# Encoder layer with a mixture of experts: which engine makes the low part of which weight chunk

**Trace summary.** How to read it: one execution, slowest core, us unless ns; L and a number is a source line. 1 busy time by engine, 2 the same in 40 slices (tenths; PEclk the granted TensorE clock), 3 DMA queues, 4 the chain that set the end, 5 groups by cost and what they waited for, 6 DMA issues and landing times. The chain is left out here.

```text
span 1333.9 us, 19178 instructions
## 1 busy us (share of the span) xinstructions
PE 1262.2 (95%) x7218; PEld 1037.6 (78%) x7219; DVE 703.7 (53%) x891; ACT 621.8 (47%) x845; POOL 350.3 (26%) x306
## 2 busy tenths in 40 slices
PE   8999999999999999999999999598999999989992
PEld 6888867788879888966788878476788888868871
DVE  5233367421476332266522475867854765775456
ACT  4222476522323222367522231766745665775445
POOL 0532000000120332000000120156653756575333
PEclk8999999999999999999999999688999999999996
DMA  6833200024363222200032553479977979898663
GB/s 221 282 121 96 64 1 2 32 95 141 112 253 126 96 95 96 94 1 2 9 113 79 179 168 148 154 247 314 309 263 223 301 240 296 259 347 274 179 203 134
DMA packets 63522, 212.34 MB, mean 159 GB/s; under 512 B 12390, under 2 KB 12902, under 8 KB 62647
## 3 DMA queue, kind: packets, MB, share of 16 engines
q1 hardware_dynamic: 49052, 178.24, 38.8%
q0 software_dynamic: 11808, 24.59, 7.1%
q10 hardware_dynamic: 2592, 8.53, 1.6%
HBM read 199.00 MB, written 34.25 MB: 175 GB/s over the span
## 5 line engine op out<-in xcount | busy, mean ns | idle before, releaser
L1509 DVE TENSOR_TENSOR wlo<-raw,whi 128x2048 fp32r<-128x2048 f32 (+1 forms) x51 | 113.7, 2230 | 175.6 <-ACT whi L1164 175.6
L1490 DVE TENSOR_TENSOR moe_lo<-moe_raw,moe_hi 128x2048 fp32r<-128x2048 f32 x81 | 185.1, 2306 | 32.8 <-ACT moe_hi L1338 32.3
L1338 ACT ACTIVATE moe_hi<-moe_raw 128x2048 fp32r<-128x2048 f32 x96 | 182.6, 1916 | 34.6 <-PE banks L741 20.1
L739 PE MATMUL banks<-xT,whi 128*128 128x512 f32 x448 | 175.8, 392 | 0.0
L740 PE MATMUL banks<-xT,whi 128*128 128x512 f32 x448 | 175.3, 391 | 0.0
L741 PE MATMUL banks<-xT,wlo 128*128 128x512 f32 x448 | 175.3, 391 | 0.0
L609 POOL TENSOR_TENSOR gated<-gated,kqv 128x512 f32<-128x512 f32 x16 | 25.3, 1597 | 489.9 <-DVE kqv L1656 489.9
L739 PE MATMUL banks<-moe_lo,xeh 128*128 128x512 f32 x368 | 146.9, 399 | 5.7 <-issue 4.1
L741 PE MATMUL banks<-moe_hi,xel 128*128 128x512 f32 x368 | 145.2, 395 | 0.0
L740 PE MATMUL banks<-moe_hi,xeh 128*128 128x512 f32 x368 | 145.1, 394 | 0.0
L1164 ACT ACTIVATE whi<-raw 128x2048 fp32r<-128x2048 f32 (+1 forms) x51 | 94.0, 1843 | 90.4 <-PE banks L741 84.8
(11 more groups left out here) (278 smaller groups left out, 2335.5 us busy)
## 6 DMA issues: line engine op xcount, KB each, us to landing
moe_raw<-in_expert_w SPq DMA_DIRECT2D x192, 512.0 KB
raw<-in_front_w SPq DMA_DIRECT2D x104, 512.0 KB, 4.9
toeplitz_rows<-bias_rows POOLq DMA_DIRECT2D x4, 1152.0 KB, 14.3
kqv<-in_x_turned SPq DMA_DIRECT2D x8, 512.0 KB, 7.7
pt<-in_x SPq DMA_DIRECT2D x2, 2048.0 KB, 9.2
x_rows<-pt ACTq DMA_DIRECT2D x8, 512.0 KB, 2.7
token_sums<-pt ACTq DMA_DIRECT2D x8, 512.0 KB, 3.6
moe_raw<-token_sums SPq DMA_DIRECT2D x8, 512.0 KB, 9.6
```

Source lines behind the costliest of these rows:

```text
L739: mm(dst, left[0], right[1], start=first, stop=False)
L1338: A(moe_hi[m % SPLIT_E], moe_raw[m % RAW_E], ACT.Copy).then_inc(e_hi, 1)
L1490: V.tensor_tensor(moe_lo[m % SPLIT_E], moe_raw[m % RAW_E], moe_hi[m % SPLIT_E].bitcast(F32), ALU.subtract).then_inc(lo_sem(m % ECH), 1)
L1509: V.tensor_tensor(view(lo, shape), view(raw[c % 2], shape), view(hi, shape).bitcast(F32), ALU.subtract).then_inc(w_split, 1)
```

**Old kernel.**

| | before |
|---|---|
| time, median of 3 runs | 1331.74 us (1330.62 to 1332.44) |
| profiled execution | 1335.64 us |
| its span | 1333.9 us |
| TensorE busy | 1262.2 us (95%) |
| VectorE busy | 703.7 us (53%) |
| ScalarE busy | 621.8 us (47%) |
| GpSimd busy | 350.3 us (26%) |
| low part of a chunk on VectorE (L1490) | 81 times, mean 2306 ns |
| high part of a chunk on ScalarE (L1338) | 96 times, mean 1916 ns |
| low part of a chunk on GpSimd (L667) | 15 times, mean 4612 ns |

**Task.**

```python
def hierarchical_moe(x, w_rg, b_rg, w_re, b_re, w_ei, w_eo):
    ...
    for e in range(N_EXPERTS):                      # 16 experts, each token goes to 2
        a, u = jnp.split(t @ w_ei[e], 2, axis=-1)   # 1024 -> 2 x 512
        y = y + gate[:, e:e + 1] * ((jax.nn.silu(a) * u) @ w_eo[e]).astype(F32)   # 512 -> 1024
    return y.astype(x.dtype).reshape(b, s, d)
```

**Modification.** GpSimd makes the low part of each expert's second chunk (number 1) in place of the third (number 2). VectorE makes the third chunk's, not in the second's place ahead of the turned product's low part, but behind the last of the next rows' low parts, just ahead of the fourth chunk's. The loader's waits follow by the shared constant, and the final parameters' load keeps waiting for the third chunk.

```diff
-POOL_C = 2
+POOL_C = 1
...
             for a in range(2):
-                c = (ECH - 1, POOL_C)[a]
+                c = (ECH - 1, 2)[a]
                 sp.wait_ge(lo_sem(c), lo_by(last, c))
...
                 gated_half(z, 0)
                 e_split(pair, b * ECH + SPLIT_E)
-                e_split(pair, b * ECH + 1 + SPLIT_E)
                 acts_lo(z, 0)
                 rows_lo(1 - b, z + 1, (0, 1))
                 gated_half(z, 1)
                 rows_lo(1 - b, z + 1, (2,))
                 acts_lo(z, 1)
                 rows_lo(1 - b, z + 1, (3,))
+                e_split(pair, b * ECH + 2 + SPLIT_E)
                 e_split(pair, b * ECH + 3 + SPLIT_E)
                 e_split(pair, b * ECH + 4 + SPLIT_E)
```

**Effect.** About level: a run takes 0.22% more time than it did.

The changed kernel takes 1336.02 us in the median of 20 runs (1331.71 to 1339.39); the kernel before, timed beside it, 1332.81 us (1330.62 to 1337.51). The ratio is 1.0022, with a 95% interval of 1.0013 to 1.0031: slower by about 3 us.

The account below looks back on a forecast made before the run. The prediction took TensorE as the bound where the change acts (busy 31.00 of 31.00 us). 1 to 3 us won and 1 to 3 us lost summed to about nil: 1331.5 us, range 1327.5 to 1336.0 us.

Parts of the forecast that it names:

- 1 to 3 us won: Expert stage, TensorE: the turned product's low part up to 2.3 us earlier saves 1 to 3 of 5.7 us of waits.
- 1 to 3 us lost: One-tile experts: the sixth chunk's later load costs 0.5 to 1.5 us in each of two or three, 1 to 3 us in all.
- counter-case: One-tile experts: DMA queues empty, ScalarE's split and activation 1.5 to 2 us late, about 1337 us; slower by over 0.2%: 0.28.
- forecast: 7: Second chunk's raw buffer: GpSimd ends at 1179.69 us, VectorE ended at 1172.43 us, so the sixth chunk's load is issued 7 us later.
- forecast: 1: Third chunk, moved to VectorE's end of the expert: 1 us later.
- hidden: Sixth chunk's load, issued 7 us later: most of the delay is hidden by transfers already queued, leaving 0.5 to 1.5 us an expert.
- which full experts absorb: Third chunk at VectorE's end of the expert: its 1 us delay is absorbed by full experts.
- already queue there: Transfers around the later load already queue, at DMA share 0.95 and 0.96, so most of its 7 us delay is hidden.

**Why the prediction was wrong.**

It forecast next to no change (1331.5 us, 1327.5 to 1336.0 us): 1 to 3 us won on TensorE's waits for the turned product's low part, 1 to 3 us lost on raw weight buffers that come free later. The kernel got slower by 0.22%, 1332.81 to 1336.02 us, just beyond the range, through the mechanism that the prediction had named as its counter-case (late loads, a late split and a late activation: about 1337 us).

**The main cause: raw weight buffers that come free later.** The change frees the second chunk's raw buffer when GpSimd has made its low part (1177.85 us in one expert), not when VectorE has, ahead of the turned product (1172.43 us before), and moves the third chunk's to VectorE's end. The loads into these buffers are the next expert's sixth chunk and the first chunk two experts on. In experts with one token tile that follow each other they are needed at once; issued late, they land late. ScalarE's waits for weights rose from 13.4 to 25.3 us over the expert stage, its activation stands behind them, and TensorE's waits for the gated product rose from 1.9 to 11.6 us. (2.7 us of that rise came with the earlier turned product alone, without loss.) Holding back one of the two loads in the kernel before made it slower by itself, with who makes which low part, and each engine's order, left as they were (the edits only add waits): 1345.3 us (1.0093) for the sixth chunk and 1341.18 us (1.0064) for the first, some 3 to 4 us of which the edits add at the first expert. Changing VectorE's order with the buffers freed within 1 us of before left the time as it was, 1331.52 us (0.9996, 0.9987 to 1.0006). With half of the weight bytes the two experts that lost 2.42 and 2.58 us lost 0.01 and 0.31 us, and the whole kernel 1.6 us.

**What was right.** TensorE's 5.7 us of waits for the turned product's low part did go (0.2 us), and the gated product, which follows ScalarE's activation, did cap what that was worth. The buffers came free about as late as forecast: counted from the start of the expert's output rows, the second chunk's 7.1 us later (forecast: 7) and the third's 1.8 us later (forecast: 1).

**"1 to 3 us won" was too much.** With the order of VectorE changed alone, so that the turned product's low part came first, its waits fell from 5.7 to 1.1 us and the gated product's rose from 1.9 to 4.6 us; the kernel was 0.04% faster, which the interval doesn't tell from nothing. The profile had it: the gated product came 1.8 us behind the turned one, so a turned product 2.3 us earlier would mostly meet the next wait.

**"1 to 3 us lost" was too little.** The prediction gave the later load 0.5 to 1.5 us in each of two or three experts. In the profiled executions two experts lost 2.42 and 2.58 us (21.28 to 23.70 us, 20.35 to 22.93 us), and the other one-tile experts next to nothing. The second of these figures is the less clean one, as it stands right behind an expert in which TensorE of the kernel before happened to stand still 1.9 us longer. In the first of them only 0.71 us is longer waiting; about 1.7 us is TensorE's clock, granted at 0.93 over this expert where it was 1.00, after a wait of 3.20 us. The prediction had no term for that.

**The step that failed** is the price of the late releases: 0.5 to 1.5 us an expert for the second chunk's buffer, "hidden" for the most part by queued transfers, and nothing for the third's, 1 us later, "which full experts absorb". Experts with two tiles do absorb it (35.5 us from first product to first product on TensorE, in both kernels). In those with one it frees the buffer of the load that ScalarE waits for last: there the first chunk two experts on was split 6.88 us after the output rows began, where it had been 4.74 us. With GpSimd's chunk given back to VectorE, so that the second's buffer came free early and the third's as late as in the changed kernel, it was 5.50 us: both late loads have a part there, where the prediction had weighed only one. That kernel took 1337.01 us, no less than the changed one, though VectorE had 2.3 us more of work in each expert.

Its argument that transfers "already queue there" was a reason for fear, not for calm: from 1172 to 1184 us the transfers carried 3.58 MB where they had carried 4.29 MB, and at a share of 0.95 and 0.96 there was little room to make that good. That the room decides is argued; what the runs show is that with half of the bytes, at a share of 0.62 to 0.69 from 1140 to 1220 us, these experts lost next to nothing.

That the second chunk's buffer alone is to blame isn't so, since the third's alone, late in the kernel before, cost some 4 us beside the first expert's, held back more than by the change (2.7 us for 1.8 us). Freeing the second's earlier in the changed kernel, ahead of a gather, gave nothing back (1336.89 us), but the later gather may have eaten it. How the loss divides between the two isn't settled.

**What to carry to other kernels.**

When work moves to another engine or another place in an engine's order, look first at what it releases, not at what it delays: here TensorE waited for no chunk's low part in the changed kernel, and yet both moves freed a load's buffer too late. Where the DMA share is near 1 over a stretch, take every later release in it for a loss until shown otherwise, and read its size from the load that is waited for last, not only from the one that was moved. An engine's wait that is ended by one producer is worth only the distance to the next producer's end.

**What the runs showed of the hardware.**

Where low parts on VectorE and GpSimd met (both read two operands from SBUF), the later one was held up. With VectorE's put where GpSimd's was running, it took 5.31 us in place of 2.28 and ended 2.16 us after GpSimd's end at 1180.84 us. The other way round, a GpSimd low part that started at 1007.42 us, while VectorE's ran from 1006.16 to 1008.44, took 5.50 us in place of 4.6. The Trainium skill, "SBUF — State Buffer", section "Who interferes with whom", says that a VectorE instruction with two SBUF inputs contends with a GpSimd one that reads SBUF, and that the order of issue decides which of the two is blocked; the traces agree. The loss doesn't need it: with GpSimd making no low part at all the kernel still took 1337.01 us.

In the changed kernel, after a gap of 3.20 us that ended at 1190.48 us, TensorE's granted clock was 0.63 in the following 4 us and a matmul took 0.63 us, not 0.39 (half rate, 1.2 of 2.4 GHz, for most of it). After a gap of 3.22 us that ended at 947.25 us it stayed at 1.00, and after one of only 2.14 us that ended at 914.99 us it was 0.57 in the following 4 us. So the length of a gap alone doesn't tell whether it costs clock, and the same wait can cost TensorE more in one place than in another. From run to run the time goes with the mean granted clock: the changed kernel took 1331.71 to 1332.34 us in three runs at 0.978 and 1336.22 to 1339.39 us in four at 0.971 and 0.972. At the same mean clock it is still the slower one: 1336.81 against 1332.92 us at 0.974, 1332.12 against 1330.32 us at 0.978 (means of 3 and 8 and of 3 and 2 runs; those of the kernel before were timed beside the experiments).

A chunk of 1 MB took 5.59 us from the release of its buffer to its use, one with half of the bytes 4.05 us. If the part that goes with the bytes halves with them, about 2.5 us (4.05 - 1.54) doesn't depend on them; this is an estimate from two loads, each with other transfers beside it.
